# Two blocks of a transformer-like model: other PSUM banks for the last products at six stage borders

## The diff under test

A second part of tile 6 is made in bank 6 at all six borders, a second part of tile 7 in the bank that the next stage uses as the fourth: 3 where an FFN follows, 1 where dsa or Hyena follows. VectorE reads them there. `halved_start` no longer waits for all four banks ahead of its first product, but for each bank ahead of that bank's first product.

```diff
+def second_bank(r, j):
+
+    return 6 if j == 6 else 3 if NEXT[r][0].startswith("ffn") else 1
...
                 for j in range(2):
-                    b, part = banks[0][j], (kt - 2, kt // 2)[j]
+                    b, part = second_bank(r, 6 + j), (kt - 2, kt // 2)[j]
                     wait_bank(b)
                     project_half(key, j, 1, b, range(part), ready, tile)
...
-                for n in range(2):
-                    for b in banks[n]:
-                        wait_bank(b)
                 for k in range(NT):
                     for n in range(2):
                         for j in range(2):
+                            if k == 0:
+                                wait_bank(banks[n][j])
                             project_half(keys[n], j, 0, banks[n][j], (k,), lambda k: ready(0, k))
...
             def added(r, j, half):
 
                 banks, scale = ended[r]
-                hs, b = HALVES[half], banks[1 - half][j - 6]
+                hs, b = HALVES[half], banks[1 - half][j - 6] if r == LAST or half == 0 else second_bank(r, j)
                 dve.wait_ge(*at("res", r, j, half))
```

## The program it belongs to

```python
def first_block(...):
    for layer in range(2):
        hn = rms_norm(h, attn_norm[layer])
        mix = hgrn2_mixer(hn, ...) if layer == 0 else dsa_mixer(hn, ...)
        h = h + mix                                  # each mixer ends in "@ w_out"
        h = h + conv_ffn(rms_norm(h, ffn_norm[layer]), w_up, conv_w, conv_b, w_down)
    return rms_norm(h, final_norm)

def second_block(...):
    for i in range(2):
        mod = silu(c) @ ada_w[i] + ada_b[i]          # sh1, sc1, g1, sh2, sc2, g2
        h = rmsnorm(x, norm1_g[i]) * (1.0 + sc1) + sh1
        y = attention_mixer(h, ...) if i == 0 else hyena_mixer(h, ...)
        x = x + g1 * y
        h = rmsnorm(x, norm2_g[i]) * (1.0 + sc2) + sh2
        x = x + g2 * conv_ffn_2(h, ...)
    return rmsnorm(x, final_g)
```

## Baseline

| what | before |
|---|---|
| median of three runs | 2846.9 us |
| the profiled execution: time / span in the trace | 2847.41 us / 2845.6 us |
| TensorE (PE) busy | 2750.3 us, 97% |
| VectorE (DVE) busy | 1746.9 us, 61% |
| ScalarE (ACT) busy | 1030.7 us, 36% |
| mean granted TensorE clock | 0.986 |
| share of the chain of waits that is PE / DVE / ACT | 89% / 5% / 2% |

### Profiler output for the unedited kernel

One profiled execution on the slowest core, in us unless ns is written; L12 is line 12 of the kernel. 1 busy time (PEld: TensorE's weight loads), 2 busy tenths in 40 slices (PEclk: granted clock), 3 DMA queues, 4 the chain that ended last, 5 costly groups with the idle time before them and its releaser, 6 DMA issues.

```text
span 2845.6 us, 35576 instructions
## 1 busy us (share of the span) xinstructions
PE 2750.3 (97%) x14468; PEld 2231.2 (78%) x14468; DVE 1746.9 (61%) x2558; ACT 1030.7 (36%) x1498; POOL 121.8 (4%) x163
## 2 busy tenths in 40 slices
PE   7999899999999999999899999999999999999999
PEld 6877688888877588888776688888888788888887
DVE  4277657574668547574656747565665788653434
ACT  3244434242333534242434734232342222442322
POOL 0000000000014300000001400000000000000000
PEclk9999999999989999999999999999999999999999
DMA  6711024343223125343321016454432100333221
GB/s 163 163 45 45 30 85 156 126 141 115 75 70 110 31 70 168 129 137 108 100 77 36 1 60 204 162 180 146 139 100 85 34 23 26 104 119 101 92 82 53
DMA packets 262378, 276.84 MB, mean 97 GB/s; under 512 B 23559, under 2 KB 230919, under 8 KB 262216
## 3 DMA queue, kind: packets, MB, share of 16 engines
q1 hardware_dynamic: 232024, 219.51, 25.3%
q10 hardware_dynamic: 30192, 55.05, 6.1%
HBM read 267.19 MB, written 7.34 MB: 96 GB/s over the span
## 4 chain that ended last, share of the span: by engine, by line
PE 89%; DVE 5%; ACT 2%; DMA 2%; issue 1%; SPq 1%; ACTq 0%; DVEq 0%
PE ps L566 24%; PE ps L568 24%; PE ps L567 24%; PE ps L1242 3%; PE ps L875 2%; PE ps L1274 2%; PE ps L1006 2%; DMA sb<-in_hgrn_w_in 1%; PE ps L1201 1%; PE ps L1023 1%; PE ps L1220 1%; PE ps L1040 1%; SPq L2736 1%; PE ps L1109 1%; PE ps L624 1%
## 5 line engine op out<-in xcount | busy, mean ns | idle before, releaser
L566 PE MATMUL ps<-sb 128*128 128x512 f32 (+2 forms) x3460 | 1289.3, 373 | 29.8 <-ACT sb L1485 5.5
L567 PE MATMUL ps<-sb 128*128 128x512 f32 (+2 forms) x3460 | 1271.5, 367 | 0.0
L568 PE MATMUL ps<-sb 128*128 128x512 f32 (+2 forms) x3460 | 1271.4, 367 | 0.0
L566 PEld LDWEIGHTS ps<-sb 128*128 128x128 f32 (+1 forms) x3460 | 655.2, 189 | 159.2 <-issue 38.9
L568 PEld LDWEIGHTS ps<-sb 128*128 128x128 f32 (+1 forms) x3460 | 654.8, 189 | 111.5
L567 PEld LDWEIGHTS ps<-sb 128*128 128x128 f32 (+1 forms) x3460 | 655.5, 189 | 108.2 <-issue 1.2
L1921 DVE TENSOR_TENSOR sb<-sb 128x2048 fp32r<-128x2048 f32 (+1 forms) x189 | 422.4, 2235 | 347.3 <-ACT sb L1360 347.3
L1360 ACT ACTIVATE sb<-sb 128x2048 fp32r<-128x2048 f32 (+2 forms) x196 | 365.1, 1863 | 291.1 <-PE ps L568 272.5
L2199 DVE SCALAR_TENSOR_TENSOR sb<-ps,sb 128x511 f32<-128x511 f32 (+1 forms) x264 | 193.6, 747 | 126.9 <-ACT sb L1607 121.7
L1607 ACT ACTIVATE sb<-ps,sb 128x512 f32<-128x512 f32 x132 | 96.0, 777 | 274.2 <-PE ps L568 274.1
L2234 DVE SCALAR_TENSOR_TENSOR sb<-sb 128x512 f32<-128x512 f32 x168 | 126.0, 750 | 12.5
(11 more groups left out here) (232 smaller groups left out, 2197.7 us busy)
## 6 DMA issues: line engine op xcount, KB each, us to landing
sb<-in_ffn_w_up SPq DMA_DIRECT2D x88, 1024.0 KB, 5.1
sb<-in_ada_w ACTq DMA_DIRECT2D x192, 256.0 KB, 3.2
sb<-in_ffn_w_down SPq DMA_DIRECT2D x32, 1024.0 KB, 5.1
sb<-in_ffn_w_down SPq DMA_DIRECT2D x16, 768.0 KB, 4.6
sb<-in_hy_w_in SPq DMA_DIRECT2D x12, 1024.0 KB, 5.4
sb<-in_hgrn_w_in SPq DMA_DIRECT2D x8, 1024.0 KB, 11.2
sb<-in_hgrn_w_in SPq DMA_DIRECT2D x16, 512.0 KB, 5.4
sb<-in_dsa_w_in SPq DMA_DIRECT2D x6, 1024.0 KB, 5.3
```

The costliest lines, as they stand in the source:

```text
L566: pe.matmul(o, al, bh, start=f, stop=False, **kw)
L567: pe.matmul(o, ah, bl, start=False, stop=False, **kw)
L568: m = pe.matmul(o, ah, bh, start=False, stop=l, **kw)
```

## A guess before measuring

The prediction took TensorE to bound the kernel, idle 9.2 us over six borders. Its gains, 4 x 1.1 + 2 x 0.55 = 5.5 us, gave 2841.4 us, with 2838.5 to 2845.0 us for 8 in 10.

## Timing with the edit

The kernel needs nearly the same time, 0.21% less.

| what | before | after |
|---|---|---|
| median of 20 runs | 2851.59 us (2845.47 to 2856.14) | 2845.29 us (2839.25 to 2851.73) |
| ratio after / before | | 0.9979, 95% interval 0.9971 to 0.9988 |
| the profiled execution: time / span | 2847.41 / 2845.6 us | 2847.88 / 2846.1 us |
| mean granted TensorE clock in that execution | 0.986 | 0.984 |

The change makes the kernel faster by 0.21%, some 6 us. The two profiled executions don't show it: the span of the one after is 0.5 us longer. The scatter of either kernel from run to run, some 11 to 12 us, is larger than the effect, so the traces have to be compared stretch by stretch.

What follows compares the result with a forecast made beforehand.

Steps and rivals of the forecast that it cites:

- TensorE's products for the first three of the next stage's four banks can go ahead: At six borders, three products follow the low half and only the fourth bank's awaits tile 7's addition: about 1.1 us each.
- not all: At each border, the gain is the length of three products, about 1.1 us, and not all of its idle time.
- the second part of tile 6 waits some 0.8 us: After FFN 0 and FFN 2, TensorE waits some 0.8 us until the modulation sums are turned out of bank 6.
- costs the next stage 0.6 us: After FFN 0 and FFN 2, the sums of squares that release the normalisation come about 0.6 us later.
- leaves a gain of 0.55 us: After FFN 0 and FFN 2, net gain put at 0.5 to 0.6 us a border, entered as 0.55.
- The sum, 5.5 us: Over the six borders, 4 x 1.1 + 2 x 0.55 = 5.5 us gained.
- The time, 2841.4 us within 2838.5 to 2845.0: Whole kernel after the change: 2841.4 us, with 2838.5 to 2845.0 us for 8 in 10.

## Review

### Why the prediction came out as it did

The measured median, 2845.29 us, lies 0.29 us above the forecast range, and the step that failed is the starting point of the sum, not the cause of the gain. The main cause of the gain: TensorE no longer waits for all four PSUM banks ahead of its first product at six stage borders. With this part alone (the waits alone) the kernel took 2841.34 us beside 2850.93 us (ratio 0.9967, 0.9955 to 0.9979); with the other part alone, the move of tile 6's second part to bank 6, it took 2850.62 us (ratio 0.9996, 0.9986 to 1.0006).

- **The forecast that TensorE's products for the first three of the next stage's four banks can go ahead, while the fourth still waits for VectorE to add tile 7's second part, so that a border gains about 1.1 us, the length of three products.** Right. At the first border three products ran from 403.36 us, the addition ended at 404.46, and the fourth bank's product came at 404.51. The four borders where bank 6 is free gained 1.08 to 1.22 us. That "not all" of the idle time is gained mattered little: after the HGRN and dsa mixers 1.11 of 1.18 us and 1.09 of 1.17 us were. With tile 7's second part in bank 6, so that the fourth product was free too, a border gained 0.10 to 0.25 us more than with the waits alone.
- **The forecast that after FFN 0 and FFN 2 the second part of tile 6 waits some 0.8 us until VectorE has turned the modulation sums out of bank 6, which costs the next stage 0.6 us and leaves a gain of 0.55 us.** The delay was right, the gain too small. By the dates of its products the second part ran 0.77 and 0.83 us later than before (TensorE was idle for 0.50 and 0.56 us of that). By the comparison with the waits alone the next stage lost 0.51 and 0.37 us of it, and these borders gained 0.9 us (without a stretch of half clock, below) and 0.98 us. What there is to gain was larger as well: with the waits alone the border after FFN 2 gained 1.35 us and not 1.1. The forecast left out the restart: there the first product came 0.34 us behind the addition before the change (0.11 us at the first border), and the fourth bank's product 0.05 us behind it after.
- **The sum, 5.5 us.** Nearly right: the medians of 20 runs differ by 6.3 us, and the ratio gives 6.0 us (3.4 to 8.3). The borders' sum in the two traces, 7.8 us, less 1.4 us for a stretch of half clock that only the trace before had, is 6.4 us: 4.5 us at the four borders where 4.4 were forecast, 1.9 us at the two where 1.1 were.
- **The time, 2841.4 us within 2838.5 to 2845.0.** Wrong, and this is the step that failed: the 5.5 us were taken off 2846.9 us, the median of three runs, as if it were known to a microsecond, with a range of some 3 us to either side. Over 20 runs the median before is 2851.59 us, 4.7 us higher, and the three runs lay in the lower part of a scatter from 2845.47 to 2856.14 us. From 2851.59 the same sum gives 2846.1 us, beside 2845.29 measured; a range for a time has to hold the scatter of its starting point as well as the error of the gain.
- **Part of the scatter, seen in one execution.** The profiled execution after was 0.5 us longer in its span than the one before although it gained 7.8 us at the borders. It lost 6.6 us between 190 and 290 us, in a stage that the change doesn't touch, where its granted clock was 0.93 and the other's 1.00. Three more traces, of kernels with the same instructions up to that point, had 1.00 there.

A detail that was overlooked: tile 7's second part was already in the fourth bank of the next stage before the change, and tile 6's in the third. In the trace before, VectorE had read tile 6's at 393.63 us, 3.9 us ahead of the next stage's first product (397.52):

```profile
393.28 0.35 DVE L1974 TENSOR_TENSOR sb<-sb,ps 128x256 f32<-128x256 f32 x1
```

So moving tile 6's second part had nothing to give at these waits. What it cost was the wait on bank 6, some 0.9 us over two borders (0.51 + 0.37). Moving tile 7's second part to bank 6 instead gained 1.0 us over the six borders beyond the waits alone, by the dates in the traces.

### What to carry to other kernels

Where a loop opens with a group of waits, put each wait in front of the first instruction that needs it; the gain is about the length of the work that fits between the first and the last of these waits, and what the restart behind the last wait took (here 1.1 to 1.4 us at a border), so add that up and not the idle time. Before moving a buffer, write down who frees the old and the new one and when: here the old place was free in time, and at two borders the new one was not. And before a time is forecast from a few runs, look at how far the runs of one kernel lie apart; here a gain of 0.1 us at a border could be read from the dates of single products, while the interval of 20 runs was 5 us wide.

### What the runs showed of the hardware

The granted clock of one and the same stretch differs from execution to execution. Between 190 and 290 us of the HGRN stage TensorE waited for the same producers by nearly the same amounts, and the granted clock was 1.00 (2.4 GHz throughout) in four traces (of the kernel before and of the three experiments) and 0.93 in that of the changed kernel, which had four stretches at 1.2 GHz and lost about 1.65 us with each. After FFN 0 a stretch at 1.2 GHz came with the end of an idle 1.78 us in the trace before (granted clock 1.00 from 766 to 769 us, 0.50 from 770.8 to 774 us), and none came with an idle 1.70 us in the kernel that only moves tile 6's second part to bank 6. What sets it off in one execution and not in the other was not tried and stays open. Over the 20 runs of the changed kernel the clock and the time go together: 2839.25 to 2843.28 us at 0.985 to 0.987, 2844.52 to 2851.73 us at 0.983 to 0.985. The Trainium skill ("TensorE: Matmul & The Clock Gate", Part 1) calls the release of the clock at a kernel's start run-variable, since what watches the activity doesn't start anew with a kernel. The five traces agree: in the first 50 us, which the change doesn't touch, the granted clock was 0.86 to 0.93.

PE's busy time didn't show the loss: it is 93.64 us of the 100 us from 190 to 290 us both before, with 582 matmuls, and after, with 543. The Trainium skill ("Perfetto Trace Analysis", Identifying the Most-Contended Engine) says that matmul busy time is no good measure of how near TensorE is to its peak; these two rows, with equal busy time and 7% fewer matmuls (39 of 582), agree.
